# Expert weights of a routed transformer block in other transfers: gate and up by 4 MB, down by 2 MB, over the same 18 MB of buffers

## The chip, the cores and the metric

The kernel runs on one core of one Trainium2 chip. The metric is the device time of one execution in microseconds, here the median of three executions of the kernel before, beside one execution that was profiled.

## The reference, cut to what matters

Two transformer blocks run one after the other on 256 tokens of width 1024, all in float32. The change touches only the expert part of the first block:

```python
logits = (xt @ w_router).astype(jnp.float32) + b_router.astype(jnp.float32)
top_v, top_i = lax.top_k(logits, TOP_K)          # 4 of 32 experts for each of 256 tokens
gates = jax.nn.softmax(top_v, axis=-1)
...
def expert_block(args):
    xb, e = args
    hdn = xb @ w_gate_up[e] + b_gate_up[e]       # 1024 x 2048 weights: 8 MB
    return clamped_swiglu(hdn) @ w_down[e] + b_down[e]   # 1024 x 1024 weights: 4 MB
...
out = jnp.zeros((T, D), y.dtype).at[tok_sorted].add(y[dest] * g_sorted[:, None].astype(y.dtype))
```

Each of the 32 experts has 12 MB of weights, 402.65 MB together (in units of 10^6 bytes), and they are read once. Ahead of the experts stand the conditioning rows, an attention mixer and the router; behind them stand a norm and the second block (feed-forward, Fourier and attention mixer, feed-forward).

## The kernel before, in words

**Buffers.** `ring` holds four slots of 4 MB (32 KB in each of 128 partitions), and the expert stage cuts it into eight places of 2 MB, numbered 0 to 7, so that slot s is places 2s and 2s+1. Place 8 is 2 MB of the `arena`. So the expert weights have nine places, 18 MB.

**Parts.** An expert's weights are read as six parts of 2 MB, in the order of use: four quarters of gate and up (two of the eight input rows of a partition each), then two halves of down. Part u = 6e + j is part j of expert e; there are 192, from 0 to 191. `PLACES` gives the place of part u by u mod 9.

**Loading.** SyncE (SP) issues all weight transfers in program order, on one DMA queue. `load_part(u)` (line 540) waits until TensorE has used part u - 9, which had the same place, and issues part u (line 555). The waits are on six counters in `part_mm`: first quarter, first half, third quarter and all of gate and up, half of down, all of down of an expert, each raised by TensorE behind the last matrix product that reads the part. The first nine parts instead wait for what held their place in the stages ahead: `release[ADA[...]]`, `release[WOUT]`, the end of the output projection (`wo1_done`), and `biased` for the place in the arena. Each transfer raises the counter in `part_full` of its place by 16 when it has landed.

**Using.** For each expert, TensorE runs, in this order: `first_half` (bias and quarters 0 and 1), `second_half` (quarters 2 and 3), both at line 1322; `selections` (1350); `gather_next` for the following expert (1304); `combine` of the expert before (1389); `down` (1379). An expert's tokens come in chunks of 32; most experts have one or two chunks, three have three, 47 together in this run. Chunk 0 waits for each part (`part_wait`); further chunks read the same parts again. A part is free when the last chunk has used it:

```python
def parts_of(e, j):

    return lambda m: part_wait(pe, 6 * e + j + m), [part_use(6 * e + j + m)[0] for m in range(2)]
```

with `parts_of(e, 0)` for the first half, `parts_of(e, 2)` for the second and `parts_of(e, 4)` for down.

**Behind the experts.** `load(g)` reads the slabs of the second block, 4 MB each, in slots 3 and 2 by turns; the first of them (`FF1`) waits for the last parts that stood in the two places of its slot.

Of the kernel before, what the change touches and what calls it, by code (L numbers as in the profile page):

```python
# [27 lines left out]
P = 128  # L28
# [3 lines left out]
KT = D // P  # L32
# [3 lines left out]
NE = 32  # L36
# [13 lines left out]
SLAB = KT * D  # L50
PARTS = 9
KEEP_ROWS = {0: (0, 0), 1: (0, 16), 2: (5, 4), 3: (0, 5), 4: (0, 5)}
KEEP_COLUMNS = {2: 2, 3: 8, 4: 4}
PLACES = (4, 5, 0, 1, 2, 6, 7, 3, 8)
DVE_TURN, ACT_TURN = 8, 8
# [33 lines left out]
def two_blocks(nc, a, const1, const2, out):  # L89
    with ExitStack() as ctx:  # L90
# [169 lines left out]
        for g in stream:  # L260
            if g < MOE0:
                slot = 1 if g == WOUT else g % 3
            elif g == WOUT2:
                slot = 1
            else:
                slot = 3 - turn % 2
                turn += 1
            if g == FF1:
                pre_uses = list(uses)
                uses = [n + len([u for u in range(6 * NE) if PLACES[u % PARTS] == 2 * k]) for k, n in enumerate(uses)]  # L270
            uses[slot] += 1
            slot_of[g], full_count[g], slab_before[g] = slot, 16 * uses[slot], last_in[slot]
            last_in[slot] = g
# [5 lines left out]
        def part_use(u):  # L279

            place = PLACES[u % PARTS]
            return place, 16 * (u // PARTS + 1 + (pre_uses[place // 2] if place % 2 == 0 and place < 2 * SLOTS else 0))

        def last_part(place):
            return max(u for u in range(6 * NE) if PLACES[u % PARTS] == place)

# [141 lines left out]
        slot_full = [sem(f"slot{s}_full") for s in range(SLOTS)]  # L428
        part_full = [slot_full[h // 2] if h % 2 == 0 and h < 2 * SLOTS else sem(f"part{h}_full") for h in range(PARTS)]

# [13 lines left out]
        def done(e, c=INL - 1):  # L444

            return INL * e + c + 2
# [84 lines left out]
        def _(sp):  # L531
            def expert_part(j, e, place):

                if j < 4:
                    w = a["w_gate_up"][0, e].rearrange("(p k) n -> p k n", p=P)
                    return part_at(place).rearrange("p (k n) -> p k n", k=KT // 4), w[:, 2 * j:2 * j + 2, :]
                w = a["w_down"][0, e].rearrange("(p k) n -> p k n", p=P)
                return down_view(place), w[:, 4 * (j - 4):4 * (j - 3), :]

            def load_part(u):  # L540
                place = part_use(u)[0]
                if u >= PARTS:
                    v = u - PARTS
                    sp.wait_ge(part_mm[v % 6], done(v // 6))
                elif place in (0, 1):
                    sp.wait_ge(*release[ADA[-1]])
                elif place in (2, 3):
                    sp.wait_ge(*release[WOUT])
                elif place in (4, 5):
                    sp.wait_ge(*release[ADA[-2]])  # L550
                elif place in (6, 7):
                    sp.wait_ge(sem("piece_mm"), wo1_done)
                else:
                    sp.wait_ge(sem("biased"), 1)
                sp.dma_start(*expert_part(u % 6, u // 6, place)).then_inc(part_full[place], 16)

# [20 lines left out]
            with nc.allow_non_contiguous_dma(reason="a few small vectors"):  # L577
# [5 lines left out]

                for u in range(2):
                    load_part(u)
                sp.wait_ge(sem("att_mm"), NHEAD // 2)
# [5 lines left out]
                for t in range(QUARTERS):  # L592
                    small(BDN[CH * t:CH * (t + 1)], a["b_down"][0], "bdn_in")
            for u in range(2, 6 * NE):
                load_part(u)
            for g in stream[stream.index(FF1):]:
# [1544 lines left out]
```

## Time and profile before

| | us |
|---|---|
| median of 3 executions | 1738.05 |
| lowest and highest | 1732.14, 1738.32 |
| the profiled execution, its own time | 1739.13 |
| its span, first to last instruction | 1737.0 |
| TensorE busy in the span | 1484.9 (85%) |
| VectorE busy | 741.0 (43%) |
| ScalarE busy | 454.4 (26%) |
| mean granted TensorE clock | 0.955 of full |

The page of the profile cuts the span into 40 slices of 43.4 us and gives a digit for the busy share in each. The expert stage is slices 6 to 27 (some 217 us to 1160 us). A share of 85% for TensorE is a mean over stages that have different limits, so what counts for this change is which wait ends last in the expert stage, and what the DMA queue does there. A matrix product in float32 appears as two records in the profile, so that a quarter of one chunk, 8 products, is "x16".

### The profile page before, as it was taken

What the parts mean: (1) busy time and instruction counts of PE and PEld (TensorE: products, weight loads), DVE (VectorE), ACT (ScalarE), POOL (GpSimd) and SP (SyncE); (2) the same over time, 40 slices, a digit from 0 to 9 for tenths busy, and PEclk for the clock granted to TensorE, in tenths of its full rate; (3) what the DMA queues carried; (4) which work ended last, traced back from release to release, by engine and by line L of the source; (5) the groups of instructions that cost most, each with busy time, mean ns of one, the idle gap of its engine ahead of it and who ended that gap; (6) DMA issues with size and microseconds to landing.
All of it is one profiled execution on the core that took longest, in us unless ns stands there. A gap on an engine that the chain in (4) does not pass through costs nothing. (4 is left out here: it accounts for less than half of the span.)

```text
span 1737.0 us, 26394 instructions
## 1 busy us (share of the span) xinstructions
PE 1484.9 (85%) x10287; PEld 855.3 (49%) x10287; DVE 741.0 (43%) x1420; ACT 454.4 (26%) x872; POOL 24.2 (1%) x48
## 2 busy tenths in 40 slices
PE   4998888888798998669977675759999999999998
PEld 3985623232232333113322111128888878788887
DVE  4635523323233233313322221337774556456764
ACT  2434400000010000000100000026563546255543
POOL 2001000000000000000000000000000000000000
PEclk9999998999899999889998888889999999999999
DMA  9848789999999999999999999972464721245460
GB/s 351 343 176 310 303 338 427 425 424 425 425 425 426 427 416 410 425 426 425 426 426 424 426 425 426 425 300 100 170 251 185 303 100 49 73 182 194 155 256 26
DMA packets 69014, 549.35 MB, mean 316 GB/s; under 512 B 6001, under 2 KB 6778, under 8 KB 44250
## 3 DMA queue, kind: packets, MB, share of 16 engines
q1 hardware_dynamic: 66392, 542.67, 76.0%
q0 software_dynamic: 1744, 3.53, 0.7%
q8 instruction: 138, 2.26, 0.5%
q10 hardware_dynamic: 690, 0.48, 0.1%
q14 instruction: 50, 0.41, 0.1%
HBM read 545.59 MB, written 1.07 MB: 315 GB/s over the span
## 5 line engine op out<-in xcount | busy, mean ns | idle before, releaser
L1322 PE MATMUL PS<-ring,arena 128*32 128x512 f32 x2768 | 346.4, 639 | 88.2 <-DMA ring<-in_w_gate_up 84.0
L1036 PE MATMUL PS<-ht_pair,weights_high 128*128 128x512 f32 x832 | 293.1, 398 | 2.7 <-DVE weights_low L1595 1.5
L1595 DVE TENSOR_TENSOR weights_low<-ring,weights_high 128x1024 fp32r<-128x1024 f32 x204 | 248.0, 1220 | 109.0 <-ACT weights_high L713 108.9
L1322 PEld LDWEIGHTS PS<-ring,arena 128*32 128x32 f32 x2768 | 86.1, 114 | 319.4 <-issue 182.7
L1964 DVE TENSOR_SCALAR arena<-PS 128x256 f32<-128x256 f32 x47 | 19.9, 424 | 523.5 <-PE PS L1322 523.5
L713 ACT ACTIVATE weights_high<-ring 128x1024 fp32r<-128x1024 f32 x204 | 214.1, 1056 | 92.5 <-PE PS L1032 92.4
L713 ACT ACTIVATE arena<-PS 128x256 f32<-128x256 f32 (+2 forms) x237 | 100.7, 432 | 515.3 <-PE PS L1379 341.3
L1038 PE MATMUL PS<-ht_pair,weights_low 128*128 128x256 f32 x832 | 232.6, 280 | 0.0
L1036 PEld LDWEIGHTS PS<-ht_pair,weights_high 128*128 128x128 f32 x832 | 156.2, 188 | 41.4 <-issue 3.6
L713 ACT ACTIVATE arena<-arena 128x256 f32<-128x256 f32 (+2 forms) x113 | 45.7, 405 | 458.1 <-DVE arena L1964 453.7
L1038 PEld LDWEIGHTS PS<-ht_pair,weights_low 128*128 128x128 f32 x832 | 156.9, 189 | 0.0
L1379 PE MATMUL PS<-ring,arena 128*32 128x512 f32 x1264 | 143.7, 594 | 12.1 <-PEq L485 10.9
L1389 PE MATMUL PS<-arena 64*128 64x512 f32 x384 | 104.7, 680 | 9.4 <-PEq L485 8.5
L1379 PEld LDWEIGHTS PS<-ring,arena 128*32 128x32 f32 x1264 | 44.4, 109 | 110.8 <-issue 106.6
L1583 DVE SCALAR_TENSOR_TENSOR arena<-arena,vals 128x512 f32<-128x512 f32 x128 | 87.7, 747 | 4.4
L1304 PE MATMUL PS<-XN,arena 128*32 128x256 f32 x768 | 54.4, 418 | 22.3 <-ACTq L485 18.8
L1389 PEld LDWEIGHTS PS<-arena 64*128 64x128 f32 x384 | 41.7, 211 | 60.1 <-issue 58.4
L1030 PE MATMUL PS<-weights_high,hidden_high 128*128 128x512 f32 x176 | 68.5, 389 | 0.0
L1032 PE MATMUL PS<-weights_high,hidden_low 128*128 128x512 f32 x176 | 68.5, 389 | 0.0
L1031 PE MATMUL PS<-weights_low,hidden_high 128*128 128x512 f32 x176 | 68.5, 389 | 0.0
L1031 PE MATMUL PS<-ht_pair,weights_high 128*128 128x256 f32 x192 | 54.3, 283 | 0.0
L1618 DVE TENSOR_TENSOR arena<-PS,arena 128x256 f32<-128x256 f32 x60 | 25.4, 424 | 60.1 <-ACT arena L713 59.8
(275 smaller groups left out, 1594.2 us busy)
## 6 DMA issues: line engine op xcount, KB each, us to landing
ring<-in_w_gate_up SPq DMA_DIRECT2D x117, 2048.0 KB, 34.5
ring<-in_w_down SPq DMA_DIRECT2D x54, 2048.0 KB, 35.1
ring<-in_w_ada SPq DMA_DIRECT2D x6, 4096.0 KB, 16.9
ring<-in_w_in SPq DMA_DIRECT2D x6, 4096.0 KB, 13.0
arena<-in_w_gate_up SPq DMA_DIRECT2D x11, 2048.0 KB, 35.1
arena<-in_w_down SPq DMA_DIRECT2D x10, 2048.0 KB, 36.4
ring<-in_ffn_wg SPq DMA_DIRECT2D x4, 4096.0 KB, 14.0
ring<-in_ffn_wu SPq DMA_DIRECT2D x4, 4096.0 KB, 17.3
```

The source lines that it names most:

```text
L713: return nc.scalar.activation(out_, in_, func, **kw)
L1030: mm(out_, lhs[0], rhs[0], start=first, stop=False, **kw)
L1031: mm(out_, lhs[0], rhs[1], start=False, stop=False, **kw)
L1032: return mm(out_, lhs[1], rhs[0], start=False, stop=last, **kw)
L1036: mm(PS[:, bank, :].rearrange("p (a t) -> p a t", a=2), high, HT_PAIR[:, :, k, :], start=first, stop=False, skip_group_check=True)
L1038: return mm(PS[:, bank, 0:T], low, HT_PAIR[:, 0, k, :], start=False, stop=last, skip_group_check=True)
L1304: ins = mm(PS[CH * t:CH * (t + 1), ROW_BANK[c % INL], 0:QC], SEL[:, tt, o:o + CH], XN[:, tt, t * QC:(t + 1) * QC], start=tt == 0, stop=tt ...
L1322: ins = mm(PS[CH * t:CH * (t + 1), c % INL, :].rearrange("p (u n) -> p u n", u=2), XTE[b][c % INL][:, KT // 2 * half + k, :], w[:, k % 2, ...
L1379: ins = mm(PS[CH * g:CH * (g + 1), DOWN_BANK[c % INL], :], HID[c % INL][:, k + j, :], w[:, k % 4 + j, h * HALF:(h + 1) * HALF], start=k == ...
L1389: ins = mm(total(tt, h), SGT[b][c % INL][r, tt * P:(tt + 1) * P], YS[c % INL][r, :], start=False, stop=False, skip_group_check=True)
L1583: return v.scalar_tensor_tensor(out=out_, in0=in0, scalar=scalar, in1=in1, op0=op0, op1=op1)
L1595: v.tensor_tensor(low, w, high, ALU.subtract).then_inc(sem("split_low"), 1)
```

## The change

The nine places stay, but they are used otherwise. Gate and up of an expert come in two transfers of 4 MB, each into a whole slot: slots 2, 0, 1 by turns (`GATE_UP_SLOTS`). Down comes in two transfers of 2 MB, in places 6, 7 (the halves of slot 3) and 8 by turns (`DOWN_PLACES`). SP issues, for each expert, gate and up 0, gate and up 1, down 0, down 1. A 4 MB transfer waits until both parts of the slab that stood in its slot are used, three slabs earlier; a half of down waits for the half that stood three halves earlier. What TensorE computes is unchanged, and so is its order; its waits now are on the counter of the slot, so quarters 0 and 1 are free to be read when both have landed, and 2 and 3 likewise. The slabs of the second block start in slot 2 and not in slot 3.

```diff
--- before.py
+++ after.py
@@ -48,10 +48,10 @@
 LAMBDA_INIT = 0.8 - 0.6 * math.exp(-0.3 * 0)
 SLOTS = 4
 SLAB = KT * D
-PARTS = 9
 KEEP_ROWS = {0: (0, 0), 1: (0, 16), 2: (5, 4), 3: (0, 5), 4: (0, 5)}
 KEEP_COLUMNS = {2: 2, 3: 8, 4: 4}
-PLACES = (4, 5, 0, 1, 2, 6, 7, 3, 8)
+GATE_UP_SLOTS = (2, 0, 1)
+DOWN_PLACES = (6, 7, 8)
 DVE_TURN, ACT_TURN = 8, 8
 TWO_SIDED = [1, 2, 3, 4, 5, 6, 7, 8, 12, 16, 23, 32, 46, 64, 91]
 CAUSAL_BUCKETS = [1, 2, 3, 4, 5, 6, 7, 8, 9, 10, 11, 12, 13, 14, 15, 16, 19, 21, 24, 27, 31, 35, 40, 46, 52,
@@ -263,11 +263,12 @@
             elif g == WOUT2:
                 slot = 1
             else:
-                slot = 3 - turn % 2
+                slot = 2 + turn % 2
                 turn += 1
             if g == FF1:
                 pre_uses = list(uses)
-                uses = [n + len([u for u in range(6 * NE) if PLACES[u % PARTS] == 2 * k]) for k, n in enumerate(uses)]
+                uses = [n + len([j for j in range(2 * NE) if (DOWN_PLACES[j % 3] == 6 if k == 3 else GATE_UP_SLOTS[j % 3] == k)])
+                        for k, n in enumerate(uses)]
             uses[slot] += 1
             slot_of[g], full_count[g], slab_before[g] = slot, 16 * uses[slot], last_in[slot]
             last_in[slot] = g
@@ -278,11 +279,18 @@
 
         def part_use(u):
 
-            place = PLACES[u % PARTS]
-            return place, 16 * (u // PARTS + 1 + (pre_uses[place // 2] if place % 2 == 0 and place < 2 * SLOTS else 0))
+
+            e, j = u // 6, u % 6
+            if j < 4:
+                g = 2 * e + j // 2
+                slot = GATE_UP_SLOTS[g % 3]
+                return 2 * slot + j % 2, 16 * (g // 3 + 1 + pre_uses[slot])
+            h = 2 * e + j - 4
+            place = DOWN_PLACES[h % 3]
+            return place, 16 * (h // 3 + 1 + (pre_uses[3] if place == 6 else 0))
 
         def last_part(place):
-            return max(u for u in range(6 * NE) if PLACES[u % PARTS] == place)
+            return max(u for u in range(6 * NE) if part_use(u)[0] == place)
 
         def slab_view(g):
             s = slot_of[g]
@@ -426,7 +434,7 @@
         part_mm = [sem(n) for n in ("first_quarter_mm", "first_half_mm", "third_quarter_mm", "gate_up_mm",
                                     "half_down_mm", "expert_down_mm")]
         slot_full = [sem(f"slot{s}_full") for s in range(SLOTS)]
-        part_full = [slot_full[h // 2] if h % 2 == 0 and h < 2 * SLOTS else sem(f"part{h}_full") for h in range(PARTS)]
+        part_full = [*(slot_full[h // 2] for h in range(7)), sem("part7_full"), sem("part8_full")]
 
 
 
@@ -529,30 +537,34 @@
 
         @block.sync
         def _(sp):
-            def expert_part(j, e, place):
-
-                if j < 4:
-                    w = a["w_gate_up"][0, e].rearrange("(p k) n -> p k n", p=P)
-                    return part_at(place).rearrange("p (k n) -> p k n", k=KT // 4), w[:, 2 * j:2 * j + 2, :]
-                w = a["w_down"][0, e].rearrange("(p k) n -> p k n", p=P)
-                return down_view(place), w[:, 4 * (j - 4):4 * (j - 3), :]
-
-            def load_part(u):
-                place = part_use(u)[0]
-                if u >= PARTS:
-                    v = u - PARTS
-                    sp.wait_ge(part_mm[v % 6], done(v // 6))
-                elif place in (0, 1):
+            def load_gate_up(e, j):
+
+                g = 2 * e + j
+                place = part_use(6 * e + 2 * j)[0]
+                if g >= 3:
+                    for m in range(2):
+                        sp.wait_ge(part_mm[2 * ((g - 3) % 2) + m], done((g - 3) // 2))
+                elif place == 4:
+                    sp.wait_ge(*release[ADA[-2]])
+                elif place == 0:
                     sp.wait_ge(*release[ADA[-1]])
-                elif place in (2, 3):
+                else:
                     sp.wait_ge(*release[WOUT])
-                elif place in (4, 5):
-                    sp.wait_ge(*release[ADA[-2]])
+                w = a["w_gate_up"][0, e].rearrange("(p k) n -> p k n", p=P)[:, 4 * j:4 * j + 4, :]
+                slab = ring[:, PART * place:PART * place + SLAB].rearrange("p (k n) -> p k n", k=KT // 2)
+                sp.dma_start(slab, w).then_inc(part_full[place], 16)
+
+            def load_down(e, j):
+                h = 2 * e + j
+                place = part_use(6 * e + 4 + j)[0]
+                if h >= 3:
+                    sp.wait_ge(part_mm[4 + (h - 3) % 2], done((h - 3) // 2))
                 elif place in (6, 7):
                     sp.wait_ge(sem("piece_mm"), wo1_done)
                 else:
                     sp.wait_ge(sem("biased"), 1)
-                sp.dma_start(*expert_part(u % 6, u // 6, place)).then_inc(part_full[place], 16)
+                w = a["w_down"][0, e].rearrange("(p k) n -> p k n", p=P)
+                sp.dma_start(down_view(place), w[:, 4 * j:4 * (j + 1), :]).then_inc(part_full[place], 16)
 
             def load(g):
                 prev = slab_before[g]
@@ -581,8 +593,7 @@
                 for g in range(1, MOE0):
                     load(g)
 
-                for u in range(2):
-                    load_part(u)
+                load_gate_up(0, 0)
                 sp.wait_ge(sem("att_mm"), NHEAD // 2)
                 small(WR, a["w_router"][0].rearrange("(k p) n -> p k n", p=P), "router_in")
                 small(BRR, bass.AP(tensor=a["b_router"].tensor, offset=a["b_router"].offset, ap=[[0, P], [1, NE]]), "router_in")
@@ -591,8 +602,16 @@
                           a["b_gate_up"][0].rearrange("e (u n) -> e u n", u=2)[:, :, t * QC:(t + 1) * QC], "bgu_in")
                 for t in range(QUARTERS):
                     small(BDN[CH * t:CH * (t + 1)], a["b_down"][0], "bdn_in")
-            for u in range(2, 6 * NE):
-                load_part(u)
+            load_gate_up(0, 1)
+            load_gate_up(1, 0)
+            for j in range(2):
+                load_down(0, j)
+            for e in range(1, NE):
+                if e > 1:
+                    load_gate_up(e, 0)
+                load_gate_up(e, 1)
+                for j in range(2):
+                    load_down(e, j)
             for g in stream[stream.index(FF1):]:
                 if g == FF1:
                     with crowded(sp):
```

How SP's instructions move, at two places. The first is the start of the expert stage: before, from the third pair of parts on (L555 is the issue in `load_part`; the names in brackets are the counters waited for, `biased` that of the arena's place).

```order
L555 DMA ring<-in_w_gate_up 128x4096 [waits ada_rows_mm] x2
L555 DMA ring<-in_w_down 128x4096 [waits split_low]
L555 DMA ring<-in_w_down 128x4096 [waits piece_mm]
L555 DMA ring<-in_w_gate_up 128x4096 [waits piece_mm]
L555 DMA ring<-in_w_gate_up 128x4096 [waits split_low]
L555 DMA arena<-in_w_gate_up 128x4096 [waits biased]
L555 DMA ring<-in_w_gate_up 128x4096 [waits first_quarter_mm]
L555 DMA ring<-in_w_down 128x4096 [waits first_half_mm]
L555 DMA ring<-in_w_down 128x4096 [waits third_quarter_mm]
L555 DMA ring<-in_w_gate_up 128x4096 [waits gate_up_mm]
L555 DMA ring<-in_w_gate_up 128x4096 [waits half_down_mm]
L555 DMA ring<-in_w_gate_up 128x4096 [waits expert_down_mm]
```

The same place of SP in the changed kernel (L555 is the issue in `load_gate_up`, L567 that in `load_down`).

```order
L555 DMA ring<-in_w_gate_up 128x8192 [waits ada_rows_mm]
L555 DMA ring<-in_w_gate_up 128x8192 [waits split_low]
L567 DMA ring<-in_w_down 128x4096 [waits piece_mm] x2
L555 DMA ring<-in_w_gate_up 128x8192 [waits first_half_mm,first_quarter_mm]
L567 DMA arena<-in_w_down 128x4096 [waits biased]
L567 DMA ring<-in_w_down 128x4096 [waits half_down_mm]
L555 DMA ring<-in_w_gate_up 128x8192 [waits gate_up_mm,third_quarter_mm]
```

Before, the arena's part is the ninth issue and stands ahead of the first wait on an expert's products. Now it is down 0 of expert 1 and stands behind gate and up 1 of expert 1, which waits for the first half of expert 0; and down 1 of expert 1, the last row but one, waits for half of down of expert 0.

The second place is SP in the middle of the stage, one expert of each. Before:

```order
L555 DMA ring<-in_w_gate_up 128x4096 [waits first_quarter_mm]
L555 DMA ring<-in_w_down 128x4096 [waits first_half_mm]
L555 DMA arena<-in_w_down 128x4096 [waits third_quarter_mm]
L555 DMA ring<-in_w_gate_up 128x4096 [waits gate_up_mm]
L555 DMA ring<-in_w_gate_up 128x4096 [waits half_down_mm]
L555 DMA ring<-in_w_gate_up 128x4096 [waits expert_down_mm]
```

In the changed kernel, one expert e; the waits are on expert e - 2 in the first and third row and on expert e - 1 in the second and fourth.

```order
L555 DMA ring<-in_w_gate_up 128x8192 [waits gate_up_mm,third_quarter_mm]
L555 DMA ring<-in_w_gate_up 128x8192 [waits first_half_mm,first_quarter_mm]
L567 DMA ring<-in_w_down 128x4096 [waits expert_down_mm]
L567 DMA arena<-in_w_down 128x4096 [waits half_down_mm]
```

Each wait before stood for one part that was used nine parts earlier. Now the wait on half of down of expert e - 1 (part 6e - 2) stands ahead of down 1 of expert e (part 6e + 5), seven parts later.

## Rows read from the trace of the kernel before

**Rows 1.** The page: DMA rate in 40 slices, then all packets.

```profile
GB/s 351 343 176 310 303 338 427 425 424 425 425 425 426 427 416 410 425 426 425 426 426 424 426 425 426 425 300 100 170 251 185 303 100 49 73 182 194 155 256 26
DMA packets 69014, 549.35 MB, mean 316 GB/s; under 512 B 6001, under 2 KB 6778, under 8 KB 44250
```

**Rows 2.** Busy time by stretch: engines, granted clock, DMA share, GB/s.

```profile
251.00:460.00 209.00, 171.44 (x1360) 59.00 (x1364) 63.04 (x143) 16.39 (x34) 0.00 (x0) 0.93 1.01 425
...
697.00:1130.00 433.00, 316.40 (x2292) 94.43 (x2292) 119.05 (x270) 27.60 (x59) 0.00 (x0) 0.89 1.01 426
1130.00:1160.00 30.00, 19.83 (x130) 5.10 (x130) 5.94 (x11) 2.40 (x4) 0.00 (x0) 0.89 0.77 308
```

**Rows 3.** Who waited for whom, 700 to 1160 us: total, times, longest.

```profile
PEld PS L1322 <- DMA ring<-in_w_gate_up: 115.6, 39, 3.9
```

**Rows 4.** The same view, 460 to 697 us.

```profile
PEld PS L1322 <- DMA ring<-in_w_gate_up: 4.1, 4, 2.2
```

**Rows 5.** All 192 issues at line 555: microseconds from issue to landing.

```profile
DMA to landing us min/median/max: 7.1/34.8/45.3
```

**Rows 6.** TensorE's timeline at the last expert: start, us, idle before it.

```profile
1130.78 3.22 PE L1322 MATMUL PS<-ring,arena 128*32 128x512 f32 x16 [2.77 <-DMA ring<-in_w_gate_up]
...
1145.43 1.92 PE L1322 MATMUL PS<-ring,arena 128*32 128x512 f32 x16 [1.44 <-DMA ring<-in_w_gate_up]
...
1152.55 1.92 PE L1379 MATMUL PS<-ring,arena 128*32 128x512 f32 x16 [0.30 <-PEq L485]
1155.18 1.92 PE L1379 MATMUL PS<-ring,arena 128*32 128x512 f32 x16 [0.70 <-DMA ring<-in_w_down]
1157.87 1.99 PE L1389 MATMUL PS<-arena 64*128 64x512 f32 x8 [0.76 <-ACTq L485]
```

**Rows 7.** The issue of part 13: first and last start, then to landing.

```profile
L555 SPq DMA_DIRECT2D ring<-in_w_gate_up x1: 328/328/328, 249.4 to 249.4; - x1
DMA to landing us min/median/max: 9.8/9.8/9.8
```

**Rows 8.** SP's timeline at the start: start, us until the last, count.

```profile
199.12 0.91 SPq L555 DMA_DIRECT2D ring<-in_w_gate_up  x2
220.64 0.33 SPq L555 DMA_DIRECT2D arena<-in_w_gate_up  x1
228.00 0.33 SPq L555 DMA_DIRECT2D ring<-in_w_gate_up  x1
229.72 6.14 SPq L555 DMA_DIRECT2D ring<-in_w_down  x2
237.25 17.45 SPq L555 DMA_DIRECT2D ring<-in_w_gate_up  x4
```

**Rows 9.** TensorE's timeline: the last quarter of expert 8.

```profile
449.91 3.64 PE L1322 MATMUL PS<-ring,arena 128*32 128x512 f32 x16 [1.25 <-DMA ring<-in_w_gate_up]
```

**Rows 10.** The issue of part 91, as in rows 7.

```profile
L555 SPq DMA_DIRECT2D ring<-in_w_gate_up x1: 328/328/328, 633.2 to 633.2; - x1
DMA to landing us min/median/max: 16.2/16.2/16.2
```

**Rows 11.** The issue of part 97, as in rows 7.

```profile
L555 SPq DMA_DIRECT2D ring<-in_w_gate_up x1: 328/328/328, 665.5 to 665.5; - x1
DMA to landing us min/median/max: 14.3/14.3/14.3
```

**Rows 12.** Issues at line 555, 700 to 1120 us: to landing.

```profile
DMA to landing us min/median/max: 20.8/39.5/45.3
```

**Rows 13.** Busy time by stretch, 40 to 60 us: as rows 2.

```profile
40.00:60.00 20.00, 19.60 (x168) 19.44 (x165) 16.51 (x18) 11.08 (x15) 0.00 (x0) 1.00 1.03 407
```

**Rows 14.** Issues at line 572, 1100 to 1300 us: to landing.

```profile
DMA to landing us min/median/max: 11.5/13.8/30.0
```

**Rows 15.** SP's and ScalarE's timeline: the second block's first slab.

```profile
1136.27 0.39 SPq L572 DMA_DIRECT2D ring<-in_ffn_wg  x1
...
1168.65 1.99 ACT L713 ACTIVATE weights_high<-ring 128x1024 fp32r<-128x1024 f32 x2
```

## The prediction

> **What bounds the kernel now.** I read the page first, then the expert stage in stretches, then the waits there, then single landings. Part u is the u-th 2 MB part, u = 6e + j; all times are microseconds of the profiled execution.
>
> From slice 6 on the queue moves 410 to 427 GB/s for twenty slices, a rate that no other stage reaches, and the DMA engines are busy all the time [rows 1, 2]. TensorE is busy for 316 of 433 us after 697 and waits there 39 times, 115.6 us in all, for gate and up weights; from 460 to 697 it waits 4.1 us for them [rows 2 to 4]. So there are two regimes. In the first stretch and after 700 the experts run at the pace of arrival. From 460 to 697, where experts with two or three chunks stand close together, TensorE is the slower one and the queue gets shorter.
>
> Two more things are to be read. First, the spacing of arrivals. At expert 31 TensorE starts quarter 0 at 1130.78 and quarter 3 at 1145.43, each on a landing: 4.88 us a part [rows 6]. Over the stage it is more: part 13 lands at 249.4 + 9.8 = 259.2 and part 191 at 1155.2, where the last half of down starts, 178 parts in 896.0 us, 5.03 each [rows 6, 7]. And from 1130 to 1160 the engines are busy for 0.77 only, while TensorE still waits for parts [rows 2, 6]. So most of the 16 DMA engines are through before the slowest, and a part lands with the slowest. The Trainium skill (DMA: Bandwidth & Descriptors, on why a DMA raises its semaphore by 16) says that the engines of one DMA finish independently and only the full 16 means that the data has landed; the 0.77 agrees.
>
> Second, the queue in front of a new transfer. The shortest time from issue to landing is 7.1, the median 34.8 [rows 5]. What is over 7.1 is backlog: in the median 27.7, between five and six parts. As long as it is above zero, an issue that comes later costs nothing.
>
> The stage ends 4.7 us after part 191 (combine from 1157.87 to 1159.86), and what follows is a chain that this change moves as a whole: the second block's first slab is issued at 1136.27, lands 30.0 later at 1166.3, and its first use begins at 1168.65 [rows 6, 14, 15].
>
> **The change, part by part.**
>
> *Start of the stage, +9.8.* Before, the arena's part 8 is issued at 220.64 in idle queue time, part 9 at 228.00, part 10 at 229.72 when the first half of expert 0 is done, and part 13 at 249.4 when half of its down is done [rows 7, 8]. Part 13 lands 9.8 after its issue, near the shortest possible, so the queue was all but empty: at 249.4 parts 0 to 12 are in. In the changed order the arena's transfer stands behind gate and up 1 of expert 1, which waits for the first half of expert 0 (229.72). That one lands at about 229.7 + 7.1 + 4.9 = 241.7, the arena's part (now part 10) at 246.6, and part 11 waits for half of down of expert 0, 249.4. Expert 0 had its weights long before, so these events don't move. So the queue is empty at 249.4 in both kernels, but with 11 parts behind it and not 13. Two parts at 4.88 are 9.8. From there on the slowest engine is the bound, so this stays to the end; nothing covers it but a gap in the queue of before, and the shortest backlogs say there is none behind 251.
>
> *A 4 MB slab is usable later, +1.9 where arrival sets the pace.* Before, TensorE worked on quarter 2 while quarter 3 arrived. Now both start when both are in. At expert 8, the last before the stretch where TensorE is the slower one, quarter 3 began on its landing at 449.91 and took 3.64 [rows 9]. Now quarters 2 and 3 begin at 449.91 + 9.8 and take 3.64 + 1.92 (a quarter at full clock, rows 6), so the end is 11.7 later and not 9.8. In the stretch behind it TensorE carries these 11.7, the queue 9.8.
>
> *A shorter look ahead, +4.5.* Half of down of expert e - 1 released part 6e + 7; it now releases part 6e + 5, and the next slab stands behind it. The backlog at that event is thus two parts, 9.8, smaller, and 1.9 smaller again in the stretch where TensorE carries 11.7. A gap opens where the time to landing was under 7.1 + 9.8 + 1.9 = 18.8. That is so twice: half of down of expert 13 (issue at 633.2, landing 16.2 later) and of expert 14 (665.5, 14.3) [rows 10, 11]. The first gap is 18.8 - 16.2 = 2.6. It pushes the queue back by as much, so the second is 18.8 - 14.3 - 2.6 = 1.9. Together 4.5. Behind 700 the smallest is 20.8, 2.0 above the mark [rows 12]. The bound below is nothing (TensorE no later than the queue, and its events a little earlier); above, 10, if TensorE is 5 us later at these two events and the 20.8 falls under the mark too.
>
> *The end, +2.5.* At expert 31 quarter 3 landed 9.75 ahead of the last part and took 1.92; down began 7.12 after its start [rows 6]. With both quarters behind one landing and a wait of some 5 us ahead of it, I take 3.22 (quarter 0 behind its wait) + 1.92, so down begins 7.12 + 3.22 = 10.34 after that landing, 0.6 behind the last part, and takes 2 x 1.92: it ends 4.4 behind the last part, where it ended 1.9 behind it. At full clock throughout it would be 1.2 and not 2.5. Ends 1.2 and 2.5.
>
> *Fewer, longer packets, -3.7.* The 24,764 packets of 8 KB and more carry the experts' 402.65 MB, 16 KB each [rows 1]: one packet is the whole contiguous run of a partition. A slab's run is 32 KB, which no row shows. With 4 KB runs the queue moves 407 GB/s, with 16 KB 425 [rows 2, 13]: on one of 16 engines 161.0 ns and 616.8 ns a packet, so (4 x 161.0 - 616.8)/3 = 9.1 ns are fixed. A slab saves each engine 8 packets, 73 ns; 60 slabs behind 249 give 4.4. Some 10 of them arrive between expert 8 and the gaps, where TensorE doesn't gain, and only lengthen the gaps: 0.7 back. Ends 0 (packets stay at 16 KB) and -4.4. I take the longer packet, since each run so far went in one. The Trainium skill (same page, on small descriptors) has about 3 cycles a packet; at the 850 MHz it gives for the fabric that is, as an estimate, 3.5 ns and 1.7 us in place of 4.4, and the sum would be 2.7 higher.
>
> *At nothing:* SP's 64 fewer issues (it waits nearly always); the second block's slabs in exchanged slots. Its first slab is issued behind the third and fourth quarter of expert 31, but queues behind part 191 anyway: 11.1 after it before (1166.3), and the same after, while its use moves 2.5 later. It had 2.3 of room before its use and now has 4.8; without the parts ahead of it in the queue, what it is late beyond that would be paid in full [rows 14, 15].
>
> Sum: 9.8 + 4.5 + 2.5 - 3.7 = +13.1 (the 1.9 is in the 4.5). On the execution's own 1739.1 that is 1752.2; it stood 1.1 above the median 1738.05, so 1751.
>
> **The rivals.**
>
> *No gaps.* TensorE could pass experts 9 to 14 with the queue never dry: 9.8 + 1.2 to 2.5 - 4.4 to 0 gives +7 to +12, around 1747. For it: the first gap is only 2.6 wide. Against: the second, 14.3, is clear.
>
> *The look ahead is too short in many places.* If quarters behind the longer waits run at the half clock (mean grant 0.89 after 697, rows 2), TensorE's half of down comes later at every expert, and events like the 20.8 open gaps too: 10 for the gaps and 3 more at the end, +20 to +28, 1760 to 1766. Against it: the median backlog of 27.7 is nearly three times the 9.8 taken away.
>
> *Faster: the uneven engines.* The 5.03 against 4.88 a part is 27 us over 178 parts. If it comes from the number of transfers or from packets of other queues that slip in between, larger transfers could take it away: 13.1 - 27 = -14, 1725. It decides (0.5% faster, that is by 8.7) from 22 of the 27 on. At half of it the result is no change. For it: nothing in the profile names the source. Against: the bytes, and the time in which others can slip in, are the same.
>
> *A fixed time per transfer.* If each transfer held the queue for a start of its own, 64 fewer would save it. But 2.10 MB at 425 GB/s are 4.93 and arrivals are 4.88 apart: nothing is left for it within a run of arrivals [rows 2, 6]. At most the 0.15 by which the mean spacing is over 4.88 could be such a start; 64 times that is 10 less, 1741. The Trainium skill (DMA: Bandwidth & Descriptors, Anatomy of one DMA) gives about 2.0 us fixed for a DMA, and by the rule of larger batches 64 would be 128 us less; the trace shows that this part is hidden when transfers stand in a queue.
>
> **How the numbers follow.** Forecast as summed, 1746 to 1758: 0.55. No gaps: 0.18. Too short in many places: 0.14. Uneven engines: all gone 0.05, half 0.06. Fixed time per transfer: 0.02. A change under 0.5% (8.7 us) can't be told from none here. Slower takes the forecast but for its lowest edge, the third case and the upper part of the second: 0.70. Same: 0.23. Faster: 0.07. The range 1743 to 1762 leaves out the faster cases and the far side of the third, about 0.2.
>
> **What would show it.** The transfers of line 555 halve in number, to 64 of 4 MB. SP issues the arena's first down at about 230 and the next half at 249.4. Times to landing fall to near 7 at two issues of down between 640 and 685. The rate of slices 6 to 25 dips there. TensorE's waits for gate and up weights are half as many and longer, about 5 us; the last part lands 10 to 11 us later than 1155.2. I am wrong if no issue behind 260 lands within 9 us, or if the spacing of arrivals over the stage is clearly other than 5.0 us for 2 MB.

## The result, and the profile after

| | before | after |
|---|---|---|
| median, us | 1737.99 (6 executions) | 1751.23 (6 executions) |
| lowest and highest | 1732.14, 1740.08 | 1748.56, 1755.94 |
| profiled execution, its span | 1739.13, 1737.0 | 1752.23, 1750.1 |

The ratio after to before is 1.0088, with a 95% interval of 1.0067 to 1.0108. The change costs 13 us, by the difference of the two spans 13.1. Of the kernel ahead later, below, one of the eight timed executions took 2517.51 us at a granted clock of 0.557 of full, where the other seven had 0.951 to 0.957; it is left out of that kernel's numbers, and nothing in the others explains it.

The page of the changed kernel: rate in 40 slices (now 43.75 us each), packets, and the expert transfers (count, KB each, median us to landing).

```profile
GB/s 352 342 206 305 267 256 426 430 427 426 428 413 429 427 348 400 427 429 426 399 426 432 424 430 426 430 360 134 169 194 200 291 149 49 49 204 193 146 258 29
DMA packets 59799, 549.35 MB, mean 314 GB/s; under 512 B 4978, under 2 KB 5755, under 8 KB 43227
...
ring<-in_w_gate_up SPq DMA_DIRECT2D x64, 4096.0 KB, 30.2
ring<-in_w_down SPq DMA_DIRECT2D x43, 2048.0 KB, 26.0
arena<-in_w_down SPq DMA_DIRECT2D x21, 2048.0 KB, 26.7
```

The bytes are the same and the rate of a full slice is a little higher, up to 432. Slices are counted from 0 here, as in the prediction. Slices 4 and 5, ahead of the experts' steady stretch, carry less than before (267 and 256 against 303 and 338, rows 1), and there are dips at slices 14 and 15 (348, 400) and 19 (399). Packets of 8 KB and more are 59,799 - 43,227 = 16,572 now, where there were 24,764: 8,192 fewer, which is what 8,192 packets of 32 KB in place of 16,384 of 16 KB give. The median time to landing has fallen from 34.8 [rows 5] to between 26 and 30: the queue is shorter.

SP's timeline at the start of the stage, then the transfer that waits for half of down of expert 0 (its start, then from issue to landing).

```profile
195.90 0.80 SPq L567 DMA_DIRECT2D ring<-in_w_down  x2
230.17 0.33 SPq L555 DMA_DIRECT2D ring<-in_w_gate_up  x1
230.54 0.43 SPq L567 DMA_DIRECT2D arena<-in_w_down  x1
249.89 0.33 SPq L567 DMA_DIRECT2D ring<-in_w_down  x1
```

```profile
L567 SPq DMA_DIRECT2D ring<-in_w_down x1: 328/328/328, 249.9 to 249.9; - x1
DMA to landing us min/median/max: 7.4/7.4/7.4
```

From 196.7 to 230.17 nothing is issued, where before the arena's part went out at 220.64 and part 9 at 228.00 [rows 8]. At 249.9 the queue is empty (7.4 is near the shortest of any issue, 7.1 [rows 5]), as it nearly was before at 249.4 [rows 7], but only 11 parts have been issued and not 13.

The two halves of down that wait for half of down of experts 13 and 14, in the same view, are the second and third pair; the first pair is the transfer just ahead of them.

```profile
L567 SPq DMA_DIRECT2D ring<-in_w_down x1: 431/431/431, 617.4 to 617.4; - x1
DMA to landing us min/median/max: 26.0/26.0/26.0
...
L567 SPq DMA_DIRECT2D arena<-in_w_down x1: 328/328/328, 644.0 to 644.0; - x1
DMA to landing us min/median/max: 7.3/7.3/7.3
...
L567 SPq DMA_DIRECT2D ring<-in_w_down x1: 327/327/327, 676.4 to 676.4; - x1
DMA to landing us min/median/max: 7.3/7.3/7.3
```

Each lands 7.3 after its issue, where parts 91 and 97, released by the same events, took 16.2 and 14.3 [rows 10, 11]. What stood ahead of the first landed at 617.4 + 26.0 = 643.4; this one landed at 651.3, 7.9 later, where a part takes 4.9: a gap of 3.0. The transfer ahead of the second was issued at 654.7 and took 22.4, to 677.1; the second landed at 683.7, 6.6 later: a gap of 1.7.

TensorE at the last expert (start, us, idle before it), as rows 6.

```profile
1146.74 5.81 PE L1341 MATMUL PS<-ring,arena 128*32 128x512 f32 x32 [4.88 <-DMA ring<-in_w_gate_up]
1156.45 6.07 PE L1341 MATMUL PS<-ring,arena 128*32 128x512 f32 x32 [3.90 <-DMA ring<-in_w_gate_up]
...
1167.83 1.92 PE L1398 MATMUL PS<-arena 128*32 128x512 f32 x16 [0.40 <-PEq L493]
1169.55 1.93 PE L1398 MATMUL PS<-ring,arena 128*32 128x512 f32 x16
1172.23 1.99 PE L1408 MATMUL PS<-arena 64*128 64x512 f32 x8 [0.75 <-ACTq L493]
```

Quarters 2 and 3 run together behind one wait and take 6.07, where quarter 3 alone took 1.92. Down begins at 1167.83, behind the last landing (1166.2, from the table below), and the two halves of down have no wait between them: the end is now TensorE's, and it comes 8.0 after the last landing instead of 4.7.

The waits for gate and up weights, 700 to 1160 us:

```profile
PEld PS L1341 <- DMA ring<-in_w_gate_up: 106.4, 24, 7.6
```

24 waits of 4.4 us, where there were 39 of 3.0 [rows 3].

Part by part, the landings of the two traces can be laid side by side, each counted from the issue that half of down of expert 0 releases. The changed kernel is 8.7 behind at part 13, 8.1 at part 87, 12.6 at part 91, 12.6 at part 103 and 10.5 at part 191. So it loses at the start and between parts 87 and 91, where its first gap is, and gains slowly in between and behind.

### The profile page after: what moved, and what is told of

It reads as the page before. It is cut to its first block and busy times, and to the rows that moved or that the text cites. A ratio compares the mean times of both kernels' runs of the same rounds, so it can differ in the third digit from the quotient of the medians.

```text
span 1750.1 us, 26391 instructions
## 1 busy us (share of the span) xinstructions
PE 1487.4 (85%) x10287; PEld 860.6 (49%) x10287; DVE 740.7 (42%) x1420; ACT 454.3 (26%) x872; POOL 24.2 (1%) x48
## 2 busy tenths in 40 slices
DMA packets 59799, 549.35 MB, mean 314 GB/s; under 512 B 4978, under 2 KB 5755, under 8 KB 43227
## 5 line engine op out<-in xcount | busy, mean ns | idle before, releaser
L1341 PE MATMUL PS<-ring,arena 128*32 128x512 f32 x3008 | 388.1, 667 | 112.3 <-DMA ring<-in_w_gate_up 107.9
L1341 PEld LDWEIGHTS PS<-ring,arena 128*32 128x32 f32 x3008 | 100.7, 121 | 374.0 <-issue 236.3
L1398 PE MATMUL PS<-ring,arena 128*32 128x512 f32 x1024 | 118.6, 594 | 7.0 <-PEq L493 7.0
L1408 PE MATMUL PS<-arena 64*128 64x512 f32 x384 | 99.4, 651 | 10.0 <-PEq L493 9.3
L1398 PEld LDWEIGHTS PS<-ring,arena 128*32 128x32 f32 x1024 | 37.2, 109 | 82.4 <-issue 81.9
L1398 PE MATMUL PS<-arena 128*32 128x512 f32 x480 | 58.0, 594 | 4.2 <-PEq L493 4.2
```

Of the source, the lines that this page charges most:

```text
L1341: ins = mm(PS[CH * t:CH * (t + 1), c % INL, :].rearrange("p (u n) -> p u n", u=2), XTE[b][c % INL][:, KT // 2 * half + k, :], w[:, k % 2, ...
L1398: ins = mm(PS[CH * g:CH * (g + 1), DOWN_BANK[c % INL], :], HID[c % INL][:, k + j, :], w[:, k % 4 + j, h * HALF:(h + 1) * HALF], start=k == ...
L1408: ins = mm(total(tt, h), SGT[b][c % INL][r, tt * P:(tt + 1) * P], YS[c % INL][r, :], start=False, stop=False, skip_group_check=True)
```

## The experiments

Two spans of the profiled executions are compared with each other, since the stages ahead end up to 8 us apart from one execution to the next: **stream**, from the issue that half of down of expert 0 releases to the last landing of an expert's weights; and **end**, from there to the end of the last combine. The executions of one kernel spread over 5 to 13 us. Medians and ratios are those of the timed executions; each ratio is against executions of the kernel before that were made in the same comparison, whose medians were 1737.5 to 1738.1, so kernels of different comparisons are better compared by their ratios. A stream is read from one execution: slab ahead and last slab split issue in the same order and differ by 1.4, so less than that tells nothing by itself. A gap, below, is the time between two landings less 4.9 for a part (9.8 for a slab).

| kernel | stream | from, to (rounded) | end | median | ratio to before, 95% |
|---|---|---|---|---|---|
| before | 905.8 | 249.4, 1155.1 | 4.7 | 1737.99 | 1 |
| changed | 916.3 | 249.9, 1166.2 | 8.0 | 1751.23 | 1.0088 (1.0067 to 1.0108) |
| arena first | 916.7 | 247.9, 1164.6 | 7.2 | 1750.04 | 1.0062 (1.0040 to 1.0084) |
| start filled | 909.0 | 249.2, 1158.2 | 7.9 | 1743.36 | 1.0030 (1.0016 to 1.0044) |
| slab ahead | 905.8 | 252.8, 1158.6 | 5.5 | 1736.93 | 0.9994 (0.9977 to 1.0011) |
| two transfers | 921.5 | 252.9, 1174.4 | 7.0 | 1756.97 | 1.0098 (1.0077 to 1.0119) |
| own counters | 918.5 | 247.7, 1166.3 | 4.7 | 1748.11 | 1.0070 (1.0046 to 1.0095) |
| last slab split | 907.2 | 254.5, 1161.8 | 4.7 | 1738.10 | 0.9993 (0.9977 to 1.0010) |
| before, one wait | 918.6 | 246.2, 1164.8 | 4.7 | 1750.99 | 1.0076 (1.0050 to 1.0102) |
| ahead later | 913.3 | 247.6, 1160.9 | 5.5 | 1747.77 | 1.0060 (1.0040 to 1.0080) |
| ahead twice | 911.6 | 248.2, 1159.8 | 8.4 | 1746.25 | 1.0059 (1.0037 to 1.0081) |

**One wait in the kernel before.** This is the issue order alone, with nothing else of the change:

```diff
@@ load_part
+                if u >= PARTS and u % 6 == 5:
+                    sp.wait_ge(part_mm[4], done(u // 6 - 1))
                 if u >= PARTS:
                     v = u - PARTS
                     sp.wait_ge(part_mm[v % 6], done(v // 6))
```

> The kernel before with one wait more: ahead of part 6e + 5 SP also waits for half of down of expert e - 1. Transfers, places, packets, counters and grain stay as before. Theory 'the loss is the issue order': at half of down of expert 0 only parts 0 to 10 are issued (+9.8), and gaps of 0.7 and 1.9 open at experts 14 and 15: +12.4, 1750. Rival 'the loss comes from the size of the transfers or the place of down': no change, 1738.

It took 1750.99, and its stream is 12.8 longer, where 12.4 were expected; the end is unchanged. SP's timeline of this kernel:

```profile
224.79 0.33 SPq L557 DMA_DIRECT2D ring<-in_w_gate_up  x1
226.50 20.04 SPq L557 DMA_DIRECT2D ring<-in_w_down  x2
246.59 4.90 SPq L557 DMA_DIRECT2D ring<-in_w_gate_up  x4
```

Part 11, the second of the two halves of down, goes out 20 us behind the first, with half of down of expert 0, where before it was 6 us [rows 8]. It is 8.5 behind the kernel before at part 13 and 10.0 at part 87, and its two gaps are 0.8 and 1.6. Size of transfers, place of down and grain (how much must be in before work on it starts) have no part in this, so the issue order, one wait that comes too early in it, is shown to be the cause of the longer stream.

**Arena first and start filled.** Two steps in the changed kernel. The first moves one half of down ahead:

```diff
             for j in range(2):
                 load_down(0, j)
+            load_down(1, 0)
             for e in range(1, NE):
                 if e > 1:
                     load_gate_up(e, 0)
                 load_gate_up(e, 1)
                 for j in range(2):
-                    load_down(e, j)
+                    if (e, j) != (1, 0):
+                        load_down(e, j)
```

> The changed kernel, but the arena's half of down of expert 1 is issued ahead of the slab that waits for the first half of expert 0. Theory 'what counts is how much is issued by 249.4, when half of down of expert 0 frees the next transfer': it lands some 20 us earlier, but the queue then only runs dry earlier, by 4.9 us, before the same wait; 0 against the changed kernel, 1751. Rival 'each transfer that falls out of the idle time at the start costs its own 4.9 us': 4.9 faster, 1746.

The second puts `load_gate_up(2, 0)` ahead of `load_down(1, 1)` as well.

> As the arena first, and also the next slab (gate and up 0 of expert 2) ahead of the half of down that waits for half of down of expert 0. Order elsewhere as in the changed kernel. Theory 'start': by 249.4 thirteen parts are issued as in the kernel before, and the queue is not empty then; the 9.8 us of the start come back but for some 1 us at the first idle stretch: 1742 to 1743. The gaps at experts 14 and 15 stay, 4 to 5 us. Rival 'the cost is the short look ahead all along the stage, not the start': 1748 or more.

Arena first left the stream as it was (916.7 against 916.3), as the theory had it; its median is 1.2 below the changed kernel's, and its interval, 1.0040 to 1.0084 or 1745 to 1753 us, holds the rival's 1746 as well as the theory's 1751, so the timed runs alone wouldn't tell them apart. The rival asked for 4.9 off the stream. SP's timeline of arena first, and its landing view for the half issued at 247.9 and the one behind it:

```profile
219.07 0.33 SPq L567 DMA_DIRECT2D arena<-in_w_down  x1
228.25 0.33 SPq L555 DMA_DIRECT2D ring<-in_w_gate_up  x1
247.91 0.33 SPq L567 DMA_DIRECT2D ring<-in_w_down  x1
```

```profile
DMA to landing us min/median/max: 7.2/16.6/26.0
```

The arena's half goes out 11 us earlier, and the queue is empty at 247.9 all the same: 7.2 to landing. Start filled took 7.3 off the stream and 7.9 off the median. What the arena's half was worth showed only when the slab behind it could go out too. This was 9.8 in the sum, and 7.3 came back. The landings show where the rest is: not in the short idle time ahead of 230, since part 13, issued at 249.16, landed 8.9 later, where the changed kernel has it in 18.6 after the same event, so all of it (9.7) is back there. The slab behind it was issued at 255.87, too late for a full queue, and landed 11.1 behind part 13 and not 9.8:

```profile
L555 SPq DMA_DIRECT2D ring<-in_w_gate_up x1: 328/328/328, 255.9 to 255.9; - x1
DMA to landing us min/median/max: 13.3/13.3/13.3
```

That is 1.3 lost again; another 0.5 goes by part 87 and 0.5 at the first gap.

**Slab ahead.** The next expert's first slab stands ahead of down 1 for every expert, with the filled start:

```diff
+            load_down(1, 0)
             for e in range(1, NE):
-                if e > 1:
-                    load_gate_up(e, 0)
                 load_gate_up(e, 1)
-                for j in range(2):
-                    load_down(e, j)
+                if e > 1:
+                    load_down(e, 0)
+                if e + 1 < NE:
+                    load_gate_up(e + 1, 0)
+                load_down(e, 1)
```

> As start filled, and for every expert e the next expert's first slab stands ahead of down 1 of e, so that two more parts are issued when the wait on half of down comes. Theory: start and both gaps come back (one gap of about 2 at another place may open), what stays is the later end by the slab's grain, +3.4, less 4.4 for the packets: 1737 to 1739. No issue behind 260 us lands within 8 us. Rival 'down 1 now arrives behind a slab and TensorE waits for it, at every expert': 1750 or more. The two theories of start alone and of all: without the gaps it is 4 to 5 faster than start filled, else equal.

1736.93: the whole loss is gone, and the transfers are still of 4 MB. The stream is as long as before, but not without a gap: the slab issued at 653.10 landed 13.0 later and 13.1 behind the part ahead of it, a gap of 3.3, and what the longer packets save (4.3, two transfers below) makes up for it. TensorE's timeline at its last experts:

```profile
1139.12 3.64 PE L1400 MATMUL PS<-ring,arena 128*32 128x512 f32 x16 [9.38 <-DMA ring<-in_w_down]
1144.27 3.64 PE L1343 MATMUL PS<-ring,arena 128*32 128x512 f32 x32
1148.83 3.64 PE L1343 MATMUL PS<-ring,arena 128*32 128x512 f32 x32 [0.92 <-DMA ring<-in_w_gate_up]
```

The wait that the rival named is there, 9.38 for down 1, but here, where arrival sets the pace, it replaces the waits for the next slab, which is in by then, and costs nothing. That isn't so where TensorE sets the pace (ahead later, next). The order has a side effect that I had not expected: TensorE has work up to 0.92 us ahead of the last slab, runs it in 3.64 and not 6.07, and the end is 5.5 and not 8.0.

**Ahead later, ahead twice.** The start as in the changed kernel; the slab stands ahead of down 1 for experts 2 to 30, or for 14 and 15 alone:

```diff
+            ahead = (14, 15)
             for e in range(1, NE):
-                if e > 1:
+                if e > 1 and e - 1 not in ahead:
                     load_gate_up(e, 0)
                 load_gate_up(e, 1)
-                for j in range(2):
-                    load_down(e, j)
+                load_down(e, 0)
+                if e in ahead:
+                    load_gate_up(e + 1, 0)
+                load_down(e, 1)
```

> The changed kernel with its start untouched; from expert 2 on the next expert's first slab stands ahead of down 1. Theory 'start 9.8 and gaps 4.7 are separate': only the gaps come back, 4 to 5 in the last landing: from half of down of expert 0 to the last landing 911.6 to 912.5 where the changed kernel has 916.3; median 1745 to 1747. Rival 'an order that looks further ahead wins back the start too': 906 and 1737.

> The changed kernel, with the next expert's first slab ahead of down 1 at experts 14 and 15 alone. Theory 'the queue runs dry at these two places and at no other behind the start': the same last landing as with the slab ahead at all experts, 911.6 to 912.5 from half of down of expert 0, and no landing within 8 us of its issue there. Rival 'the short look ahead costs a little everywhere': 915 to 916.3, no gain.

Two slabs moved ahead among 128 issues take 4.7 off the stream, all that the two gaps had. The halves of down between 258 and 720 us, ahead twice; the same view of arena first, where the gaps remain, has 7.3 as its first number.

```profile
DMA to landing us min/median/max: 12.0/25.7/40.0
```

The swap at all later experts took 3.0 off, less than two swaps did, and less than expected (a stream of 913.3 against 911.6 to 912.5, a median of 1748 against 1745 to 1747). The two traces show the place. The slab that waits for the first half of expert 14 was issued 407.9 us after the start of the stream and landed 13.0 behind the part ahead of it, a gap of 3.2; in ahead twice it was issued 404.4 after it and landed 9.7 behind, no gap. TensorE came to that event later. At expert 8 it had waited 5.6 for the half of down that stood behind a slab, and from there to 655 it waits only 0.5 for weights, so it sets the pace itself and carries the delay along:

```profile
476.46 3.39 PE L1401 MATMUL PS<-arena 128*32 128x512 f32 x16 [5.60 <-DMA arena<-in_w_down]
```

Ahead twice has no wait for down from 460 to 656. No run separates this wait from other causes, but slab ahead (4.3 waited at 473.66, a gap of 3.3) shows the same. So the order that is best at a gap is not best everywhere. Neither kernel wins the start back, as expected; ahead twice, at 1746, is in its range.

**Two transfers, own counters.** Each slab in two transfers of 2 MB, first on the one counter of the slot, then with a counter for each:

```diff
-                sp.dma_start(slab, w).then_inc(part_full[place], 16)
+                for m in range(2):
+                    sp.dma_start(slab[:, 2 * m:2 * m + 2, :], w[:, 2 * m:2 * m + 2, :]).then_inc(part_full[place + m], 16)
```

(with `part_full[place]` and twice the count in the first of them).

> The changed kernel, but each slab in two transfers of 2 MB, one behind the other, on the one counter of the slot, so that all waits and the grain stay and the packets are 16 KB again. Theory 'a packet has some 9 ns fixed': 3.7 to 4.4 slower than the changed kernel, 1755. Rival 'packet length is free': 0, 1751. Rival 'the page's three cycles a packet': 1.7 slower, 1753.

> As two transfers for a slab, but each transfer raises a counter of its own, so TensorE may start quarter 2 when quarter 3 is still on its way; the issue order and SP's waits are those of the changed kernel. Theory 'grain': the end of the stage behind the last landing falls from some 7 to 8 us to 5 and the gaps get 1.9 smaller, 5 us faster than two transfers on one counter: 1751 to 1752. Rival 'the grain costs nothing, TensorE only waits elsewhere': 1757, no change.

Two transfers: the stream is 5.2 longer than in the changed kernel, the median 5.7. But 0.9 of the 5.2 is in the gaps, of which the first is 4.0 here and 3.0 in the changed kernel, so 4.3 is left. Its packets are those of before again:

```profile
DMA packets 69015, 549.36 MB, mean 313 GB/s; under 512 B 6001, under 2 KB 6778, under 8 KB 44250
```

So the fewer, longer packets are worth 4.3 us here (4.3/60 slabs = 72 ns a slab and engine, 9 ns a packet saved), as the 4.4 of the sum had it. The estimate from the three cycles a packet of the Trainium skill (DMA: Bandwidth & Descriptors, Why small descriptors are slow), 1.7, is too small by this run. The run changes the number of transfers together with that of packets, so a small fixed time of each transfer isn't told apart from it; for the packets speaks that in the traces a packet of 16 KB took 613 ns and one of 32 KB 1214 ns in the median, 12 less than two of 16 KB.

A counter for each quarter takes 3.0 off the stream and 2.3 off the end, 5.3 together, and 8.9 off the median (4.9 by the two ratios). The 3.0 are at the first gap, which is 0.7 and not 4.0: there TensorE's lateness by the grain comes back into the stream. The end is 4.7 as before. It then has the issue order of the changed kernel with the grain and the packets of before, and its stream, 918.5, is that of the kernel before with one wait, 918.6.

**Last slab split.** Slab ahead, with the very last slab in two transfers:

```diff
+                if g == 2 * NE - 1:
+                    sp.dma_start(slab[:, 0:2, :], w[:, 0:2, :]).then_inc(part_full[place], 16)
+                    sp.dma_start(slab[:, 2:4, :], w[:, 2:4, :]).then_inc(sem("last_quarter_in"), 16)
+                    return
                 sp.dma_start(slab, w).then_inc(part_full[place], 16)
```

> The order of slab ahead, and the very last slab alone (gate and up 1 of expert 31) in two transfers with a counter each. Theory: only the last slab's grain is ever paid, as the stage is bound by arrival; 2 to 3 us faster than slab ahead, 1734 to 1735, so 0.2% faster than before. Rival 'TensorE's slow start behind the wait, not the grain, makes the end late': equal to slab ahead, 1737.

1738.10, no gain. The end fell to 4.7, but slab ahead had it at 5.5 already, so there was 0.8 to be had and not 2 to 3, and the stream of this execution was 1.4 longer. I had carried the 8.0 of the changed kernel over to a kernel whose TensorE comes to the last slab without a wait. Neither version beats the kernel before; both equal it within 0.2%.

## Why the prediction was right, point by point

The sum was +13.1 for the profiled execution, 1752.2; it took 1752.23, and the span grew by 13.1. The mechanism was right: the queue runs empty at the named event and gaps open at the two named places. That the figure fits to the tenth is luck, since its terms were off by up to 1.3 both ways.

- **Start, +9.8.** Shown: the queue is empty at 249.9 with 11 parts issued, and one added wait brings the loss into the kernel before. Not each missed transfer costs, only what is issued by the event that ends the emptiness (arena first: nothing; with the slab: 7.3). The size holds by luck in part. Part 12 was not in at 249.4 but landed at 251.3, and part 13 took 9.8 and not 7.1 [rows 7], so by the prediction's own rows part 13 would land 7.1 + 9.8 = 16.9 after the event in place of 9.8, 7.1 late. It was 8.7 late: part 11 landed 7.4 after its issue and the slab behind it another 11.1 later, where 9.8 was assumed. Where the kernel before has one wait and its own packets, the lag grows from 8.5 at part 13 to 10.0 at part 87; what adds this 1.5 stays open.
- **Grain, 1.9 at expert 8.** TensorE's timeline of the changed kernel there:

```profile
459.36 6.46 PE L1341 MATMUL PS<-ring,arena 128*32 128x512 f32 x32 [5.67 <-DMA ring<-in_w_gate_up]
```

  The slab's second half began 9.45 later than quarter 3 before and ended at 465.82, 12.3 later [rows 9]: 2.8, not 1.9. The 3.64 + 1.92 assumed that the second of two quarters is at full clock; the two took 6.46, at a granted clock of 0.56 of full.
- **Gaps, +4.5.** At the two places named, 3.0 and 1.7, together 4.7; and two slabs moved ahead there take exactly that back. Part by part beside the kernel before all of it is at the first (8.1 behind at part 87, 12.6 at part 91 and again at part 103), since before parts 95 to 100 came with 1 us of delay four times without a gap in the queue. So the sum of the two was met, the split into 2.6 and 1.9 was not. The place with 20.8 before [rows 12] came close: the half of down that the same event releases, issued at 856.7, landed 7.7 later, with no gap ahead of it.
- **End, +2.5.** Measured 3.3, for the same reason as the grain: 6.07 in place of 5.14. How much it is depends on the wait ahead of the last slab, as slab ahead shows.
- **Packets, -3.7.** The packet is 32 KB. At part 87 the changed kernel is 8.1 behind, where the kernel before with one wait is 10.0, and from part 103 to the end it gains 2.1 more: 4.0 together. The direct comparison gives 4.3. The 4.4 was near, and the trace's two rates were the right source. The 0.7 that it took back for longer gaps was not seen: with the shorter packets the first gap was longer, 4.0 against 3.0.
- **At nothing.** The second block's first slab is issued at 1162.8 and landed 15 us later, ahead of its first use at 1183.01, as said. The stages around the expert stage make the rest: 13.1 = 0.5 (ahead of 249.9) + 10.5 + 3.3 - 1.3 (behind the last combine, 577.1 before and 575.9 after), up to rounding. The last is no effect of the change that I can name: over all kernels here that stretch (span less the end of the last combine) varies from 572 to 578.

Of the rivals, "no gaps" is refuted by the issues at 644.0 and 676.4, "too short in many places" by ahead twice, "a fixed time per transfer" in the size that the rule of larger batches gives by two transfers, which has 64 transfers more and is 5.7 slower, not 128. The 2.0 us that the prediction took from the Trainium skill (DMA: Bandwidth & Descriptors, Anatomy of one DMA) are given there for transfers that GpSimd issues; those here are SP's. "Uneven engines" as a gain did not come: the stream without its gaps has 5.02 a part (180 parts from 257.3 to 1166.2, less 4.7) against 5.03 before, though its packets are longer. What makes one engine later than the others stays open; no run was made for it.

## What to carry to other kernels

In a stream that is bound by arrival, ask at each wait of the issuing queue how much has been issued when it ends; the time from issue to landing, less its shortest value, is the room that an issue has, and a change of order takes from it what is no longer issued by then. Waits on the issuing queue should stand in the order in which they come true: here the half-down wait stood ahead of a slab that could already go. Moving the slab ahead everywhere is not the best order either, since the transfer behind it then comes later, which costs where the computing engine sets the pace. Larger transfers changed little by themselves (9 ns for each packet saved); what they moved was how many parts one wait holds back and how much must be in before work starts, and the latter is paid where arrival sets the pace of a later compute-bound stretch and at the very end.

## What the runs showed of the hardware

- A contiguous run of 32 KB in a partition went as one packet of 32 KB, and packets of 16 KB in its place, in twice as many transfers, cost 5.2 us over 252 MB, 0.9 of it in a longer gap.
- On an empty queue the issues of 2 MB landed as early as 7.1 to 7.4 us later, and in the changed kernel the one of 4 MB at 230.17 landed 11.9 later (its landing view below).
- Behind an empty queue the second transfer came late too: the slab behind the half of down issued at 249.89 landed 11.1 after it, those behind 644.02 and 676.39 11.2 and 10.9 after, where slabs of a full queue mostly come 9.7 to 9.8 apart.
- 32 matrix records behind a wait of 3.9 to 5.7 us took 5.8 to 6.5 us, and 3.64 where the wait was 0.9. In the changed kernel the granted clock was 0.60 of full over the last slab, behind a wait of 3.9, in slab ahead 1.00 (2.4 GHz), where TensorE had worked until 0.9 ahead of it; the 16 records behind a wait of 9.4 there took 3.64 at 0.50 (1.2 GHz).

```profile
DMA to landing us min/median/max: 11.9/11.9/11.9
```

The busy time by stretch, columns as rows 2: the last slab of the changed kernel, then down 1 and the last slab of slab ahead.

```profile
1156.40:1162.60 6.20, 6.07 (x32) 1.30 (x32) 0.00 (x0) 0.00 (x0) 0.00 (x0) 0.60 0.46 196
...
1139.00:1143.00 4.00, 3.64 (x16) 0.59 (x16) 0.00 (x0) 0.18 (x1) 0.00 (x0) 0.50 0.81 311
...
1148.80:1152.50 3.70, 3.64 (x32) 0.94 (x32) 0.00 (x0) 0.00 (x0) 0.00 (x0) 1.00 0.50 208
```
